# Four buffers of split gate weights moved ahead of the activation tiles in on-chip memory

## The diff under test

The two `w_hi` and the two `w_lo` buffers (each 256 values, 1,024 bytes, a partition) are allocated right behind `lo` and ahead of `xt`. Tiles lie one behind the other in the order of allocation. So `xt`, `hall` and the tiles up to `gate_first` come to lie 4,096 bytes higher, and `eps` and what follows stay where they were. No instruction changes but for addresses.

```diff
         hi = [sb(f"hi{s}", BLOCK, F32R) for s in range(SPLIT_SLOTS)]
         lo = [sb(f"lo{s}", BLOCK, F32R) for s in range(SPLIT_SLOTS)]
+        w_hi = [sb(f"w_hi{s}", T, F32R) for s in range(2)]
+        w_lo = [sb(f"w_lo{s}", T, F32R) for s in range(2)]
         xt_t = sb("xt", 32 * T, F32R)
         xt = xt_t[:, :].rearrange("p (k w t) -> p k w t", k=16, w=2)
         xt_hi, xt_lo = xt[:, :, 0], xt[:, :, 1]
...
         gate_first = sb("gate_first", GATE_GROUP * T)
-        w_hi = [sb(f"w_hi{s}", T, F32R) for s in range(2)]
-        w_lo = [sb(f"w_lo{s}", T, F32R) for s in range(2)]
         eps = sb("eps", 1)
```

## The computation

```python
# peer_ffn, for each token: 8 heads x 16 chosen experts
a = jax.nn.gelu(jnp.einsum('chkd,cd->chk', expert_u[ec], hc).astype(jnp.float32))
w = (gc * a).astype(hc.dtype)
return jnp.einsum('chk,chkd->cd', w, expert_v[ec])
```

## The kernel as it stood

| | |
|---|---|
| median of 3 runs | 3079.28 us |
| profiled execution | 3080.09 us, span 3078.3 us, TensorE clock granted 0.999 |
| PE busy | 3047.7 us (99%), 14774 matmuls |
| VectorE, ScalarE busy | 2023.4 us (66%), 1501.2 us (49%) |
| L602, L603, L604 (plain products) | 1924 matmuls each, mean 398, 389 and 390 ns |
| L901, L902, L903 (`expert_v`) | 1024 matmuls each, mean 396, 396 and 397 ns |
| L831, L832 (products with `expert_u`) | 2304 matmuls each, mean 399 and 280 ns |

### Its profile

One profiled execution on the slowest core, in us unless ns is written; L12 is line 12 of the kernel. 1 busy time (PEld: TensorE's weight loads), 2 busy tenths in 40 slices (PEclk: granted clock), 3 DMA queues, 4 the chain that ended last, 5 costly groups with the idle time before them and its releaser, 6 DMA issues.

```text
span 3078.3 us, 44643 instructions
## 1 busy us (share of the span) xinstructions
PE 3047.7 (99%) x14774; PEld 2492.5 (81%) x14774; DVE 2023.4 (66%) x3616; ACT 1501.2 (49%) x2444; POOL 554.1 (18%) x335
## 2 busy tenths in 40 slices
PE   8999999999999999999999999999999999999999
PEld 7888787788888888888877777777778888887787
DVE  4567677656877777655555555555565776678865
ACT  4445464554545454544444444444464445556554
POOL 0000000000088878787000000000000000000000
PEclk9999999999999999999999999999999999999999
DMA  7777554566577777777676666666666556654355
GB/s 236 256 255 240 165 164 144 165 186 206 171 180 183 182 183 183 182 187 193 206 233 208 212 210 208 211 208 226 188 188 195 179 163 190 192 180 135 107 159 179
DMA packets 198300, 587.99 MB, mean 191 GB/s; under 512 B 54688, under 2 KB 55328, under 8 KB 197136
## 3 DMA queue, kind: packets, MB, share of 16 engines
q1 hardware_dynamic: 149920, 539.82, 56.1%
q0 software_dynamic: 47936, 46.06, 7.4%
q10 hardware_dynamic: 304, 0.30, 0.0%
HBM read 565.00 MB, written 21.10 MB: 190 GB/s over the span
## 4 chain that ended last, share of the span: by engine, by line
PE 57%; DVE 1%; DMA 0%; ACT 0%; issue 0%; SPq 0%; DVEq 0%; ACTq 0%
PE bank L602 8%; PE bank L604 8%; PE bank L603 8%; PE bank L903 8%; PE bank L902 8%; PE bank L901 8%; PE bank L831 6%; PE bank L832 3%; PE bank L667 1%; PE bank L572 1%; PE bank L679 0%; DMA raw<-in_w_v 0%; DVE lo L1503 0%; PE bank L690 0%; PE bank L689 0%; PE bank L688 0%
## 5 line engine op out<-in xcount | busy, mean ns | idle before, releaser
L1503 DVE TENSOR_TENSOR lo<-raw,hi 128x512 fp32r<-128x512 f32 (+2 forms) x1530 | 1313.6, 870 | 911.1 <-ACT hi L1064 899.8
L1064 ACT ACTIVATE hi<-raw 128x512 fp32r<-128x512 f32 (+2 forms) x1530 | 1181.8, 775 | 1470.9 <-PE bank L604 624.0
L831 PE MATMUL bank<-xt,hi 128*128 128x512 f32 x2304 | 818.9, 399 | 5.5 <-DVE lo L1503 4.9
L602 PE MATMUL bank<-hi,xt 128*128 128x512 f32 (+1 forms) x1924 | 766.4, 398 | 6.8 <-DVE lo L1503 6.6
L604 PE MATMUL bank<-hi,xt 128*128 128x512 f32 (+1 forms) x1924 | 750.2, 390 | 0.0
L603 PE MATMUL bank<-lo,xt 128*128 128x512 f32 (+1 forms) x1924 | 748.7, 389 | 0.0
L832 PE MATMUL bank<-xt,lo 128*128 128x256 f32 x2304 | 645.4, 280 | 0.0
L452 POOL DMA_INDIRECT gates_scratch<-picked,place x256 | 497.2, 1942 | 259.0 <-DVE picked L2011 154.6
L831 PEld LDWEIGHTS bank<-xt,hi 128*128 128x128 f32 x2304 | 432.3, 188 | 122.5 <-issue 19.0
L832 PEld LDWEIGHTS bank<-xt,lo 128*128 128x128 f32 x2304 | 435.0, 189 | 0.0
L602 PEld LDWEIGHTS bank<-hi,xt 128*128 128x128 f32 x1924 | 363.0, 189 | 86.6 <-issue 14.5
(11 more groups left out here) (214 smaller groups left out, 1637.7 us busy)
## 6 DMA issues: line engine op xcount, KB each, us to landing
raw<-in_w_u SPq DMA_DIRECT2D x256, 512.0 KB, 3.6
raw<-in_w_v SPq DMA_DIRECT2D x256, 512.0 KB, 3.5
raw<-in_w_ein SPq DMA_DIRECT2D x128, 512.0 KB, 4.1
raw<-in_w_oin SPq DMA_DIRECT2D x72, 512.0 KB, 3.6
raw<-in_w_att SPq DMA_DIRECT2D x64, 512.0 KB, 4.3
raw<-in_w_gate SPq DMA_DIRECT2D x64, 512.0 KB, 3.6
gates_scratch<-u_low POOLq DMA_DIRECT2D x16, 1024.0 KB, 7.5
raw<-in_w_out SPq DMA_DIRECT2D x32, 512.0 KB, 3.7
```

The costliest lines, as they stand in the source:

```text
L602: pe.matmul(acc, xh, h_[:, s], start=first, stop=False)
L831: pe.matmul(acc[:, :], h_[:, s], xt[:, tile].rearrange("p w t -> p (w t)"), start=first, stop=False)
L1064: act.activation(hi[d][:, c], raw[s][:, c], ACT.Copy).then_inc(hi_ready, 2 // parts)
L1503: dve.tensor_tensor(lo[d][:, c], raw[s][:, c], hi[d][:, c].bitcast(F32), ALU.subtract)\
```

## On the chip

About level: a run takes 0.24% less time than it did.

The changed kernel takes 3071.84 us (median of 10 runs, 3070.78 to 3073.70) against 3079.14 us before on the same chip (10 runs): ratio 0.9976, 95% interval 0.9967 to 0.9985. It is 7.3 us faster, and the interval leaves out 1.

The account below looks back on a forecast made before the run. The expert output stage, always busy on TensorE, would become bound by the conversion chain: two blocks 5.55 us instead of 5.63, 128 such pairs saving about 10 us of 3079, hence 3069 us, range 3055 to 3080.

Parts of the forecast that it names:

- the operand's address sets the step: Expert output stage: the stationary operand's place makes a step 0.2345 us, not 0.2267; 7.8 ns each, at most 24 us.
- the price is one of alignment to 128 bytes: Four gate-weight buffers of L901 to L903: not beginning at a multiple of 128 bytes costs 7.8 ns a matmul.
- The starting place: Where the four buffers begin before the change: 72 bytes past a multiple of 128, packed as listed.
- The rival that the prediction held for slower: Stationary against moving tile counts: moved activation tile pays 7.8 ns in 1,924 x 3 matmuls, 45 us, 3124 us; slower 0.05.
- the chain over ScalarE's copy and VectorE's difference becomes the limit: Expert output stage: last matmul of one block to first of the block after next, 3.06 us, no slack, would limit.
- the 11 steps between: Expert output stage: matmul steps added to the chain per two blocks, 11 x 0.2267 + 3.06 = 5.55 us.

Follow-up runs that it names:

- the chain behind it shortened: Both kernels, VectorE writing only the first 512 of 1,024 columns of each remainder tile in the expert output stage: changed kernel 3055.15 us, kernel before 3078.75 us.
- the half remainder: Changed kernel, VectorE writing only the first 512 of 1,024 remainder columns in the expert output stage, the other half left stale: 3055.15 us, ratio 0.9922.

## Afterwards

### Why the prediction was right, and which step was not

The main cause: the changed buffers lie a multiple of 512 bytes from the start of the moving tile, where they were 96 bytes off one. With that a matmul of the expert output stage starts every 226.7 ns instead of 234.1 (measured with the chain behind it shortened: 2,647 and 2,563 matmuls in 600 us, 3055.15 and 3078.75 us in all, 23.6 us apart). Moving the four buffers with the activation tile and the work area left in place gave 3071.87 us, the whole gain. The buffers' conversion chain takes back the rest, so that the change is worth 7.3 us.

- **That the operand's address sets the step: right.** The prediction put the price of the buffers' place at 7.8 ns a step and at most 24 us, from the difference between two stages. With the chain out of the way 7.7 ns and 23.6 us were measured.
- **That the price is one of alignment to 128 bytes: wrong.** This is the step that failed. The buffers at a multiple of 128, but 128 bytes off the moving tile's place, took 232.3 ns a step, not 226.7. With `xt` put 128 bytes off the moving tile, at a multiple of 128, the median step of the plain products rose from 227 to 232 ns and the kernel took 3102.19 us; with all tiles moved by the same 128 bytes they were back at 226.7 ns, and it took 3070.18 us. The rival that the prediction held for slower, that the place of the stationary tile against the moving one counts, is the one that these runs bear out; it did not make this change slower, because the move of 4,096 bytes kept the activation tile at a multiple of 512 from `hi`, where 21 steps of the plain products still took 4.76 us. That the new place has offset 0 was luck: the prediction asked for a multiple of 128, and the place it chose is also a multiple of 512 from `hi`. Nor does the time of the change speak for the prediction's rule: with the buffers 128 bytes off, and the chain shortened, the kernel took 3074.22 us, close to the 3071.84 of the change. The starting place was also misread: in the built program it is 96 bytes past a multiple of 128, not 72, as `token`, of 8 bytes, takes 32 there.
- **That the chain over ScalarE's copy and VectorE's difference becomes the limit: right.** The prediction had it at 3.06 us with no slack before; after the change it took 3.01 us on average, 3.04 in the block shown with the result. Halving VectorE's difference saved 0.8 us of 3079.53 before the change, which its interval (0.9989 to 1.0007) does not tell from nothing, and 16.7 us of 3071.84 after it.
- **The size: 7.3 us, where 10 were forecast (3069 us, range 3055 to 3080; measured 3071.84).** The term that was off is the 11 steps between, put at 0.2267 us. Where the chain limits they are slower: in the changed kernel's trace the 11 took 0.2320 us each on average over the stage, the first of a block 0.263 and the next ten 0.229 (with the half remainder the 11 took 0.2268). At 0.2320, two blocks take 11 x 0.2320 + 3.01 = 5.56 us, and the stage shows 713.5 / 128 = 5.57. At the forecast 5.55 us they would have saved 3 us more. Why these steps are slower was not shown.

### What to carry to other kernels

Where TensorE alternates weight loads and matmuls without a gap, compare the distance between the starts of two matmuls, not their recorded duration (226.7 ns and some 390 ns in the plain products here), across stages of the same shape; a difference of a few ns there is paid by every matmul (7.7 ns by 3,072 of them here, 23.6 us), and the place of the tiles is a suspect. A place to try for the stationary tile is a multiple of 512 bytes from the start of the moving one, which took 226.7 ns a step here where remainders of 96 and 128 took 234.1 and 232.3; and check after any change in the order of allocation that no other pair has left that place: `xt` 128 bytes off it cost 22.7 us here. Then look at what will limit next: here more than two thirds of what the place was worth stayed hidden behind a conversion chain that had no slack.

### What had not been expected of the hardware

In these runs the step went with the distance between the stationary and the moving tile, for 128 x 128 weights and 512 float32 columns at a granted clock of 1.00:

| stationary tile from the moving one, remainder of 512 bytes | ns from start to start |
|---|---|
| 0 (plain products before and after; gate weights after, chain shortened) | 226.7 |
| 128 (gate weights, chain shortened; plain products with `xt` moved, median 232) | 232.3 |
| 96 (gate weights before, chain shortened) | 234.1 |

At 512 columns a remainder of 256 was not run, so whether it would do as well as 0 stays open, and so does what on the chip ties the step to the distance. The narrow product of 320 columns has both 0 and 256, but cannot decide it: at a granted clock of 1.00 its steps took 147 ns (median) at either before the change, and 147 too with `xt` moved by 128 bytes. The weight load's recorded duration gives no hint of the distance, 187 to 189 ns on average in all. Also open is why the products with `hi` as the stationary and `xt` as the moving tile lost so little at the same 128 bytes the other way round (a remainder of 384). A pair of them, 512 and 256 columns, took 359 ns from start to start on average both there and at remainder 0 (medians 353 and 350); that is more than 1.5 x 226.7 = 340 ns, so something else may set their pace.
